# 3-tap and 4-tap convolutions of a hybrid decoder as 128x32 strips held in the MLP's hidden buffer

### Which function is being tuned?

```python
# x: (8, 2048, 1024) f32, 4 layers
for l in range(4):
    u = rms_norm(x, pre_mix_g[l]) @ w_in[l]
    u_conf, u_sc, u_att, u_lru = split(u, [512, 1280, 2048])
    # A: GLU -> causal depthwise conv, 31 taps -> group norm -> swish
    y_a = conformer_conv_mixer(u_conf, conf_dw_w[l], conf_dw_b[l], conf_gn_g[l], conf_gn_b[l])
    # B: b_gate * causal_depthwise_conv(c_gate * xs, sconv_w), 3 taps, 256 channels
    y_b = short_conv_mixer(u_sc, sconv_w[l])
    # C: block-sparse attention, 4 heads
    y_c = moba_attention(u_att)
    # D: causal_depthwise_conv(xr, lru_conv_w) + lru_conv_b, 4 taps, 256 channels,
    #    then two block-diagonal gates, a linear scan over time, times gelu(gate)
    y_d = rglru_mixer(u_lru, ...)
    x = x + rms_norm(concatenate([y_a, y_b, y_c, y_d]) @ w_out[l], post_mix_g[l])
    h = rms_norm(x, pre_mlp_g[l])
    x = x + rms_norm(square(relu(h @ mlp_w1[l])) @ mlp_w2[l], post_mlp_g[l])
```

### What does the change do?

The 3-tap and the 4-tap convolution take the strip form too: for each of the two halves of 128 channels and each group of 32 channels in it, one DMA writes four shifted copies to the 128 partitions, and one 128x32 matmul does all taps (a 3-tap filter has a zero tap). The strips lie in slots 16 to 31 of the buffer of hidden activations, which are free between the second MLP matmuls of one stage and hidden step 16 of the next. The 31-tap strips also come by one DMA per group of 32 channels, where four were used, with the partition order changed to suit. The tap matrices, 128x32 each, are made once per layer for all, where they were made twice per stage. The stage order is written as a table of positions; it gives the same order as before but for the attention: within one hidden step all scores come ahead of the masks and the value products, where they alternated.

```diff
+            pairs = [(h, kt) for h in range(4) for kt in range(4 * t + 4)]
+            each = (last - first) / len(pairs)
+            for p, pair in enumerate(pairs):
+                put(0.6 + math.floor(first + p * each), "sc", i, *pair)
+                if pair[1] >= 4 * t:
+                    put(0.61 + math.floor(first + p * each), "tri", i, *pair)
+                put(0.62 + math.floor(first + (p + lag) * each) if p + lag < len(pairs) else 31.9, "pv", i, *pair)
...
-            out += [("bcx", i, 0), ("bcx", i, 1), ("dgs", i, 0), ("dg", i, 0)]
+            if t == 0:
+                step(("dgs", 0), "dgs", i)
...
-        dgs = sb("dgs", [128, 7, 128], BF16)
+        dgs = sb("dgs", [128, 2, 8, 32], BF16)
+        strips = {(grp, c): hid[:, at + 4 * c:at + 4 * c + 4, :] for grp, at in (("s", 16), ("r", 24)) for c in range(2)}
...
-        identb, tri, fold = cb[:, 0, :], cb[:, 1, :], cb[:, 2, 0:32]
+        identb, tri, fold, unit = cb[:, 0, :], cb[:, 1, :], cb[:, 2, 0:32], cb[:, 2, 32:64]
...
+        def four_shifts(rows):
+
+            return bass.AP(rows.tensor, rows.offset, [rows.ap[0], [1, 4], rows.ap[1]])
+
...
-                    for k in range(4):
-                        e.dma_start(out=strip[32 * k:32 * k + 32, g, :], in_=gc[32 * g:32 * g + 32, c, 4 - k:4 - k + SW]).then_inc(*d_st[c].up(i, 16))
+                    e.dma_start(out=strip[:, g, :], in_=four_shifts(gc[32 * g:32 * g + 32, c, 1:1 + SW])).then_inc(*d_st[c].up(i, 16))
+
+            def tapped(i, grp, c):
+
+                if i >= 2:
+                    sp.wait_ge(*p_y.at((i - 2, 7, 3)))
+                if i:
+                    sp.wait_ge(*p_conv.at((i - 1, grp, c)))
+                sp.wait_ge(*v_pad.at((grp, i, c)))
+                if grp == "r":
+                    sp.wait_ge(*a_rg.at(("r", i, c)))
+                else:
+                    sp.wait_ge(*v_cx.at((i, c)))
+                src = gr if grp == "r" else gs
+                for g in range(4):
+                    e.dma_start(out=strips[grp, c][:, g, :], in_=four_shifts(src[32 * g:32 * g + 32, c, 29:29 + T])).then_inc(*d_taps[grp, c].up(i, 16))
 
             e.dma_start(out=par[:], in_=par_d).then_inc(*d_par.up("in", 16))
...
+                elif kind in ("rg", "bcx"):
+                    i, c = a
+                    tapped(i, "r" if kind == "rg" else "s", c)
...
-                    if grp == "s":
-                        src, taps, ntap, reader = gs, dgs[:, 0:3, :], 3, (v_sc, (i, c))
-                        pe.wait_ge(*v_cx.at((i, c)))
-                        pe.wait_ge(*v_dg.at((i, c, "s")))
-                    else:
-                        src, taps, ntap, reader = gr, dgs[:, 3:7, :], 4, (a_lru, ("xc", i, c))
-                        pe.wait_ge(*a_rg.at(("r", i, c)))
-                        pe.wait_ge(*v_dg.at((i, c, "s")))
-                    pe.wait_ge(*v_pad.at((grp, i, c)))
-                    bank, before = mm_r.take(("conv",) + a, reader)
+                    pe.wait_ge(*d_taps[grp, c].at(i))
+                    pe.wait_ge(*v_dg.at((i // 4, "s")))
+                    bank, before = mm_r.take(("conv",) + a, (v_sc, (i, c)) if grp == "s" else (a_lru, ("xc", i, c)))
                     wait_for(pe, before)
-                    for k in range(ntap):
-                        off = 32 - (ntap - 1) + k
-                        q = e.matmul(psb[bank][:], lhsT=taps[:, k, :], rhs=src[:, c, off:off + T], start=(k == 0), stop=(k == ntap - 1))
+                    for g in range(4):
+                        q = e.matmul(psb[bank][32 * g:32 * g + 32, :], lhsT=dgs[:, int(grp == "r"), 4 * c + g, :], rhs=strips[grp, c][:, g, :], start=True, stop=True)
                     q.then_inc(*p_conv.up(a))
...
                 elif kind == "dgs":
-                    i, c = a
+                    i, = a
                     l = i // 4
                     dve.wait_ge(*d_cb.at("in"))
-                    if c:
-                        dve.wait_ge(*p_conv.at((i, "r", 0)))
-                        dve.wait_ge(*p_conv.at((i, "s", 0)))
-                    elif i:
-                        dve.wait_ge(*p_conv.at((i - 1, "r", 1)))
-                        dve.wait_ge(*p_conv.at((i - 1, "s", 1)))
-                    for at, n, base in ((0, 3, 110), (3, 4, 116)):
-                        w = par[:, l * NPL + base + c * n:l * NPL + base + (c + 1) * n]
-                        q = e.tensor_tensor(out=dgs[:, at:at + n, :], in0=identb.unsqueeze(1).broadcast_to([128, n, 128]), in1=w.unsqueeze(2).broadcast_to([128, n, 128]), op=ALU.mult)
-                        q.then_inc(*v_dg.up((i, c, "s")))
+                    if i:
+                        for grp in "sr":
+                            for c in range(2):
+                                dve.wait_ge(*p_conv.at((i - 1, grp, c)))
+                    w = par[:, l * NPL + 110:l * NPL + 126].rearrange("p (a b) -> p a b", a=2)
+                    e.tensor_tensor(out=dgs[:], in0=unit.unsqueeze(1).unsqueeze(1).broadcast_to([128, 2, 8, 32]), in1=w.unsqueeze(3).broadcast_to([128, 2, 8, 32]), op=ALU.mult).then_inc(*v_dg.up((l, "s")))
...
+                    if n >= 16 and m + 1 < NI:
+                        dve.wait_ge(*p_conv.at((m + 1, "sr"[n // 8 - 2], n // 4 % 2)))
...
-    fold = np.tile(0.5 * np.eye(32, dtype=np.float32), (4, 4))
+    eye = np.repeat(np.eye(32, dtype=np.float32), 4, axis=0)
+    fold = np.concatenate([0.5 * eye, eye, eye, eye], axis=1)
...
-        par[:, b + 46:b + 110] = lag.reshape(8, 4, 2, 4, 32).transpose(1, 4, 2, 0, 3).reshape(128, 64)
-        par[:, b + 110:b + 116] = cw(f("sconv_w")[l])
-        par[:, b + 116:b + 124] = cw(f("lru_conv_w")[l])
+        par[:, b + 46:b + 110] = lag.reshape(8, 4, 2, 4, 32)[:, ::-1].transpose(4, 1, 2, 0, 3).reshape(128, 64)
+        taps = np.zeros((2, 4, 256), np.float32)
+        taps[0, 1:4] = f("sconv_w")[l]
+        taps[1] = f("lru_conv_w")[l]
```

More of the change, by code:

```diff
@@ L1 @@
+import math
 import numpy as np
@@ L16 @@
 NL_ALL = 4
-NPL = 124
+NPL = 126
 BIG = 32768.0
@@ L92 @@
+ALONE = {}
+SCORES = [(0.0, 31.0, 3)] * 4
 AHEAD = 8
-SPREAD = 31
-LAG = 3
+STAGE = 100.0
 SW = 28 + T
[L98 to L115, removed]
@@ L127, in norm, with put, step @@
         return out + [("nr", i, gb)] + [("nh", i, gb, c) for c in range(8)]
[L129 to L135, removed]
+    slots = []
     for s in range(NI + 1):
         i, m, f = (s if s < NI else None), s - 1, s - 2
+        def put(at, *stage):
+            slots.append((STAGE * s + at, len(slots), stage))
+        def step(key, *stage):
+            put(ALONE.get(key, AT[key]) if s == 0 else AT[key], *stage)
@@ L138, in stage_order @@
         if f >= 0:
-            out += [("yev", f, 7)]
+            step("yev7", "yev", f, 7)
+            step("yst7", "yst", f, 7)
+            step("pr24", "pr", f, 24)
+            for c in range(4):
+                step(("px24", c), "px", f, 24, c)
+                step(("xstore", c), "xstore", f, c)
         if i is not None:
             t = i % 4
-            out += [("bdload", i), ("k", i, 0), ("k", i, 1)]
-        if f >= 0:
-            out += finish(f)
-            if i is None:
-                out += stores(f, 0, 4)
@@ L147, in stage_order @@
[L147 to L156, removed]
-            out += [("bcx", i, 0), ("bcx", i, 1), ("dgs", i, 0), ("dg", i, 0)]
-            pairs = [(h, kt) for h in range(4) for kt in range(4 * t + 4)]
-            chain = chains(i)
@@ L160, in stage_order @@
[L160 to L202, removed]
-    out = []
[L205 to L222, removed]
-        else:
-            out += w2
@@ new lines, in stage_order @@
+            step("bdload", "bdload", i)
+            if t == 0:
+                step(("dgs", 0), "dgs", i)
+            for ts in range(4):
+                step(("v", ts), "v", i, ts)
+            for kind in ("k", "q", "rg", "glu", "bcx", "dg", "sout", "xc", "bd", "zc", "mean", "cen", "var", "rs", "cout", "ix", "scan"):
+                for c in range(2):
+                    step((kind, c), kind, i, c)
+            for c in range(2):
+                for grp in ("r", "s", "c"):
+                    step(("conv", grp, c), "conv", i, grp, c)
+                for k in range(3):
+                    step(("ri", c, k), "ri", i, c, k)
+                for k in range(2):
+                    step(("swish", c, k), "swish", i, c, k)
@@ new lines, in stage_order @@
+            step("gelu", "table", "gelu_apprx_tanh_and_others")
+            step("exp", "table", "natural_log_exp_and_others")
+            if t >= 2:
+                step("gate", "gate", i)
+                step("sel", "sel", i)
+            if f >= 0:
+                step("xload", "xload", i)
+            first, last, lag = SCORES[t]
+            pairs = [(h, kt) for h in range(4) for kt in range(4 * t + 4)]
[5 more added lines that the diff above has]
+                put(0.62 + math.floor(first + (p + lag) * each) if p + lag < len(pairs) else 31.9, "pv", i, *pair)
@@ new lines, in stage_order @@
```

(120 more changed lines are left out.)

97 lines of the change are left out of this document (37 added, 60 removed), and 10 rows, old and new, of tables (AT, CHAIN).

### What does the profiler show before the change?

How to read it: one execution, slowest core, us unless ns; L and a number is a source line. 1 busy time by engine, 2 the same in 40 slices (tenths; PEclk the granted TensorE clock), 3 DMA queues, 4 the chain that set the end, 5 groups by cost and what they waited for, 6 DMA issues and landing times.

```text
span 3334.2 us, 50444 instructions; the slowest of 8 cores (3330.3 to 3334.2 us)
## 1 busy us (share of the span) xinstructions
PE 3064.5 (92%) x14912; PEld 1396.8 (42%) x15200; DVE 1770.3 (53%) x3339; ACT 1495.2 (45%) x2547; POOL 784.6 (24%) x1484
## 2 busy tenths in 40 slices
PE   5499999999899999989999999999989999999987
PEld 2143444444343444434444344444434444444433
DVE  2455474554746455564654645555474654645462
ACT  3544453553345355363444445345443444545401
POOL 2022213122231222212222221221322222121221
PEclk9699999999999999999999999999999999999999
DMA  9288979979898998979989798996999989797886
GB/s 204 34 127 117 166 127 145 169 112 165 147 156 158 140 183 112 168 123 140 190 123 173 132 154 153 137 181 99 161 159 144 185 120 174 117 148 133 123 148 118
DMA packets 260389, 480.25 MB, mean 144 GB/s; under 512 B 34848, under 2 KB 56224, under 8 KB 259744
## 3 DMA queue, kind: packets, MB, share of 16 engines
q0 software_dynamic: 212544, 386.49, 78.5%
q10 hardware_dynamic: 17136, 67.12, 6.7%
q1 hardware_dynamic: 30448, 23.39, 2.9%
HBM read 812.02 MB, written 33.55 MB: 254 GB/s over the span
## 4 chain that ended last, share of the span: by engine, by line
PE 76%; issue 8%; DVE 7%; ACT 7%; DMA 2%; ACTq 0%; SPq 0%; DVEq 0%; POOL 0%; POOLq 0%
PE ps L430 28%; PE ps L618 26%; PE ps L607 7%; PE ps L431 4%; PE ps L531 3%; PE ps L549 2%; DVE sb_hid L1020 2%; PE ps L468 2%; ACT sb_pt L744 1%; PE ps L559 1%; DMA sb_wb<-w_in 1%; PE ps L575 1%; DVE sb_hid L1022 1%; DVE sb_R L1061 1%; DVE sb_R L1038 1%
## 5 line engine op out<-in xcount | busy, mean ns | idle before, releaser
L415 POOL DMA_DIRECT2D sb_wb<-w x1024 | 542.4, 530 | 1833.3 <-PE ps L431 1246.0
L430 PE MATMUL ps<-sb_hB,sb_wb 128*128 128x512 bf16 x3518 | 868.7, 385 | 46.1 <-DVE sb_hid L1022 40.6
L618 PE MATMUL ps<-sb_hid,sb_wb 128*128 128x512 bf16 x4020 | 892.5, 379 | 4.8 <-issue 0.2
L618 PEld LDWEIGHTS ps<-sb_hid,sb_wb 128*128 128x128 bf16 x4096 | 399.5, 98 | 479.7 <-issue 1.9
L430 PEld LDWEIGHTS ps<-sb_hB,sb_wb 128*128 128x128 bf16 x3584 | 343.6, 99 | 475.8 <-issue 106.6
L744 ACT ACTIVATE sb_pt<-ps 128x512 bf16<-128x512 f32 (+3 forms) x640 | 319.9, 529 | 424.5 <-PE ps L531 278.1
L430 PE MATMUL ps<-sb_hA,sb_wb 128*128 128x512 bf16 x1964 | 478.8, 381 | 11.4 <-DVE sb_hA L902 7.3
L843 ACT COPY sb_R<-ps 128x512 f32<-128x512 f32 x256 | 149.8, 585 | 647.2 <-PE ps L618 529.7
L1020 DVE TENSOR_SCALAR sb_hid<-ps 128x512 bf16<-128x512 f32 x512 | 351.6, 687 | 163.9 <-PE ps L431 154.4
L1022 DVE TENSOR_TENSOR sb_hid<-sb_hid,ps 128x512 bf16<-128x512 bf16 x512 | 352.3, 688 | 55.5 <-DVE sb_hid L1020 2.7
L430 PEld LDWEIGHTS ps<-sb_hA,sb_wb 128*128 128x128 bf16 x2016 | 196.8, 98 | 242.7 <-issue 16.1
(11 more groups left out here) (114 smaller groups left out, 2623.5 us busy)
## 6 DMA issues: line engine op xcount, KB each, us to landing
sb_wb<-w POOLq DMA_DIRECT2D x1024, 256.0 KB, 5.4
sb_wb<-w_in POOLq DMA_DIRECT2D x320, 256.0 KB, 5.9
sb_wb<-w_out POOLq DMA_DIRECT2D x128, 256.0 KB, 5.0
xs<-sb_x ACTq DMA_DIRECT2D x48, 512.0 KB, 11.9
sb_x<-xs ACTq DMA_DIRECT2D x48, 512.0 KB, 12.1
sb_R<-sb_gc SPq DMA_DIRECT2D x512, 33.8 KB, 8.0
out<-sb_x ACTq DMA_DIRECT2D x16, 512.0 KB, 7.8
sb_x<-x ACTq DMA_DIRECT2D x3, 2048.0 KB, 20.0
```

What stands on the lines that cost most here:

```text
L415: e.dma_start(out=wb[slot][:], in_=w_d[l, j]).then_inc(*d_wb[slot].up(key, 16))
L430: e.matmul(psb[bank][:], lhsT=wt[:, kc, :], rhs=h[:, kc, :], start=(kc == 0), stop=False)
L618: q = e.matmul(psb[bank][:], lhsT=wt[:, k, :], rhs=hid[:, 8 * qt + k, :], start=(qt + k == 0), stop=(qt == 3 and k == 7))
```

### How long did it take before?

| | before |
|---|---|
| time, median of 3 | 3336.58 us (3336.28 to 3338.07) |
| profiled execution: its time / span of the slowest core | 3335.84 us / 3334.2 us |
| TensorE matmul (PE) busy | 3064.5 us, 92% |
| VectorE (DVE) busy | 1770.3 us, 53% |
| ScalarE (ACT) busy | 1495.2 us, 45% |
| GpSimd (POOL) busy, issuing weight loads | 784.6 us, 24% |
| mean granted TensorE clock | 0.980 |
| DMA share, 200 to 1400 us, by 200 us | 0.89, 0.93, 0.87, 0.95, 0.93, 0.92 |
| TensorE idle before the hidden matmuls, for VectorE's product (L1022) | 40.6 us, 44 times |
| chain that ended last | PE 76%, issue 8%, DVE 7%, ACT 7%, DMA 2% |

### What was predicted before the run?

The prediction took TensorE to bound the kernel in the first half of each of the 16 mixer stages. It summed 27 + 5 - 3, or 29 us less, to 3307 us, range 3288 to 3324.

### Did it help?

Run time went up by 5.1%.

The changed kernel took 3508.5 us, against 3336.6 us before: a ratio of 1.051, with a 95% interval of 1.048 to 1.055. Times in this document are those of executions in which both dies ran undisturbed. The range of the prediction, 3288 to 3324 us, is missed by far, and on the other side.

What follows compares the result with a forecast made beforehand.

Steps and rivals of the forecast that it cites:

- The added copies: On the DMA queues, four strips per stage add 33.6 MB in all, an estimated 4.2% on engines about 90% busy.
- the step on the weights: Weights land 5.4 us after issue with eleven slots of about 1.73 us ahead, so TensorE should not see the traffic.
- the wait for the new strips themselves: Only in stage 0, with no hidden layer to hide behind, a landing of 8.0 us may expose about 3 us.
- The strongest opposite case of the prediction: On nearly full DMA engines, late strips and delayed weights cost 3 us per stage, about 3352 us; slower had chance 0.06.
- The saving of matmul time: Each mixer stage's first half: four short convolutions fall from 3.2 to 0.95 us; TensorE loses 35 us, 27 reaching the end.
- VectorE's part: Building tap matrices falls from 39.5 us to under 3 us; TensorE waits 40.6 us for hidden-layer products; 5 us gain.
- The order of scores and value products: Inside a hidden step, the changed order of scores and value products should be worth nothing.

### Why was the prediction wrong?

**The added copies were taken to be harmless, and they are the result.** The prediction said that the new strips add 4.2% to the DMA engines, that weights land 5.4 us after issue with eleven slots ahead, and that TensorE would see nothing but 3 us once, in the first stage. The traffic was sized well, and the step on the weights held: TensorE waited 2.0 us in all for them. The step that failed is the wait for the new strips themselves: it was put at nothing in fifteen stages and at 3 us in the first, from the 8.0 us that the old 31-tap copies took to land. In fact TensorE waits for the 3-tap strips in every one of the 16 stages, 173.1 us in all (8.7 us of it in the first), and the profiled span grew by 172.7 us. Strips and weights go through the DMA engines one packet each in turn (326 against 325 packets in 4 us), so what counts is how many packets of the strip queue must pass before the convolution. Each copy of a new strip is 144 packets where an old one was 48, and 2304 packets lead up to the 3-tap convolution where 768, in as many copies, led up to the 31-tap one before. With the bytes of the short convolutions' strips cut to a quarter and their packets kept, 152.0 us of waiting stayed; with the same bytes in a quarter of the packets (only the first of four groups of 32 channels copied) the wait was gone and the time was 3335.6 us.

The Trainium skill, DMA: Bandwidth & Descriptors, section Queues, rings and completion order, says that each DMA engine takes turns between the queues that have work for it, packet by packet. The traces of these runs agree: 326 and 325 packets in 4 us with two queues at work, and 273, 274 and 276 with three, when the 3-tap copies were issued from ScalarE.

**A warning stood in the profile before.** The median of 5.4 us for a weight is one over the whole execution. In the kernel before, between 985 and 1030 us, the stretch of one stage in which the strips are copied, weights landed after 13.2 us in the median, since the DMA engines were full there (share 1.05 to 1.14 in the windows of 4 us from 1004 to 1024 us). The share of about 90% is an average over this stretch and emptier ones. The old strips landed after 8.7 us even there, with a third of the packets in each copy, so their landing alone did not tell what the new ones would take. The strongest opposite case of the prediction, strips and weights that come late on nearly full engines, had the right mechanism for the strips with a size of 3 us per stage; the measured one was 10.8 us. It was given 3352 us, and slower a chance of 0.06.

**The 31-tap strips were late as well, behind the others.** With the 3-tap convolutions moved to hidden step 15, where their strips are there in time, the kernel took 3431.9 us: no wait for their strips, but 70.2 us for the 31-tap strips at step 3, which the 4-tap copies hold up in the queue. The prediction had not asked what the new copies do to the old ones.

**TensorE also came back slower.** During the wait its granted clock fell to 0.50 (windows from 1064 to 1072 us), the lower of the two levels, 1.2 GHz in place of 2.4 GHz, and was 0.63 in the 4 us in which it started again. The 31-tap convolution right behind took 3.02 us, against 1.91 us before. Over the execution its matmuls were busy 86.7 us with the stall and 64.1 us with the short convolutions' strips in a quarter of the packets, where there is no stall. These 22.6 us hardly show in the total, because another wait shrank by nearly as much: with the stall TensorE waited 2.9 us for ScalarE ahead of the group norm's means, without it 24.5 us.

**The saving of matmul time was right in kind and too large.** The forecast took 0.24 us for each short convolution in strips, and 2.2 us saved per stage. On the timeline a 4-tap one takes 0.33 us and the change to narrow matmuls 0.10 us ahead of it, 0.43 us where it was 0.87 us. By the same reading a 3-tap one alone saves 0.22 us of 0.65, and the one beside the 31-tap convolution 0.42 us of 0.74 (it takes 0.23 us, and 0.09 us ahead): 1.5 us per stage, 24 us in all, not 35 (the forecast took 0.74 us for both 3-tap ones). The 0.24 us was read within a row of narrow matmuls, and there it holds (0.23 us); three of the four convolutions stand alone between wide matmuls and pay some 0.10 us going in and 0.10 us coming out. Of that about 1.0 us per stage is seen in hidden steps 1 to 13 once the stall is gone, 16 us; where the rest goes was not followed.

**VectorE's part gave nothing that could be seen.** Its matrices did fall from 39.5 us to 2.7 us (4 instructions of 682 ns), but TensorE's wait for its hidden products is 38.6 us after and 40.9 us with a quarter of the packets, against 40.6 us before. The 5 us counted for it are not found.

**The order of scores and value products was not free.** The prediction put it at nothing, without a reason. With a quarter of the packets the kernel took 3335.6 us in the new order and 3325.0 us in the old one, so it costs about 11 us, most of it in the fourth tile of each layer, the one with the most attention matmuls; with the short convolutions put back and the new order kept, the kernel was 0.3% slower than before, and most of that too lay in the fourth tiles. Which wait carries it is not settled: TensorE's wait for the exponentials is 35.1 us in the new order and 31.1 us in the old one, which explains 4 us of it.

Together: without the stall and with the old order the change brought 12 us (3325.0 against 3336.6 us), not 29, and that in a kernel that leaves out three quarters of the short convolutions' copies; no run has all copies in time. That the kernel became slower is the work of the copies alone: without the stall, and with the new order, it was as fast as before (3335.6 us).

### What carries over to other kernels?

A copy that is small in bytes can be large in packets. Where it shares the DMA engines with a stream that always has work queued, count the packets ahead of the one that is wanted, times the length of a whole turn of the queues, and set that against the date at which it is wanted, in that stretch and not in the mean of the execution. The turn is not the same everywhere: the strips' queue went on by 54 packets per us while a third queue had work, and by 81 with two at work in the windows shown. When an engine is freed of work by copies, also ask what these copies stand in front of: here a second strip, wanted at the same step, was 4.4 us per stage late and was hidden by the first. And a reordering that comes along with a change is a change of its own, with a price to be measured.

### What was not expected of the hardware?

- The turns are by packet whatever its size: 290 against 288 packets when most of the strips' rows had 256 bytes, 326 against 325 when nearly all of them had 1080 bytes.
- A second issuing queue is a second turn. The 3-tap copies landed 11.6 us after issue in the median from ScalarE's queue, 16.2 us from SyncE's, with the same traffic in all.
- Issuing takes longer while earlier copies of the same queue are under way: eight 3-tap copies took SyncE 15.72 us to issue in the stage shown. The median for one was 1.4 us from SyncE, behind the other strips, and 0.6 us from ScalarE's queue. That a full queue holds up the issuer is the likely reason, and is not shown.
- Going from 128-wide to 32-wide matmuls cost 0.10 us each time, and going back as much (0.33 us from the first of four narrow matmuls to the next wide one, 0.23 us to the next narrow one): about half of a short convolution that stands alone.
